# Operand sums of a Strassen-Winograd product made after the transposition instead of before it

### What is the reference?

```python
x  = x + einsum("bsc,cd->bsd", y_mix, w_out)            # output projection, residual
xn = rms_norm(x, norm_mlp_g)
hid = square(relu(einsum("bsd,df->bsf", xn, w_mlp_in)))  # 1024x1024 by 1024x4096, the large product
x  = x + einsum("bsf,fd->bsd", hid, w_mlp_out)
```

### Which lines change?

Tiles 4 to 7 are transposed whole (unit `b`, eight 128x128 blocks where it had four), and no sum is transposed any more. The sums t1 and t2 are made by VectorE with the transposed tile in PSUM as one operand, t3 and t4 by GpSimd (the last t3 by VectorE) in SBUF; for this ScalarE also copies each transposed tile 0 to 3 back to `ymix`. Units `u` and `v` read SBUF and pass ScalarE and VectorE without TensorE. P1 of the second column block now stands ahead of P2 of the first, and only one unit (the last `b`) is left among the products. P7 of block 0 waits for the last `v`, P3 of block 0 for the last `b`. Left out below are a semaphore's name and two waits that now count `xlo_done` instead of `tr_done`.

```diff
...
 PROD = ("P1", "P2", "P3", "P4", "P5", "P6", "P7")
-W1_HEAD = [("P1", 0), ("P2", 0), ("P1", 1), ("P2", 1), ("P6", 0), ("P5", 0), ("P7", 0)]
+W1_HEAD = [("P1", 0), ("P1", 1), ("P2", 0), ("P2", 1), ("P6", 0), ("P5", 0), ("P7", 0)]
 W1_ORDER = (W1_HEAD + [("P3", 0), ("P4", 0), ("P6", 1), ("P7", 1), ("P5", 1)]
...
-        UNITS_T = ([("x", t) for t in range(4)] + [("b", 4), ("b", 5), ("b", 6), ("u", 4), ("b", 7), ("u", 5), ("u", 6),
-                    ("u", 7), ("v", 4), ("v", 5), ("v", 6), ("v", 7)])
+        UNITS_T = ([("x", t) for t in range(4)] + [("b", t) for t in range(4, NT - 1)] + [("u", t) for t in range(4, NT)]
+                   + [("v", t) for t in range(4, NT)] + [("b", NT - 1)])
+        TURNED = [n for n, (kind, _) in enumerate(UNITS_T) if kind in "xb"]
         NPROD2 = NBLK * len(W2_ORDER)
         def unit_bank(n):
-            return (PT, SC)[n % 2]
+            return (PT, SC)[TURNED.index(n) % 2]
...
             if kind == "b":
-                return unit_bank(n)[:, 0:HALF].rearrange("p (k c) -> p k c", c=P)
-            return unit_bank(n)[:, :].rearrange("p (a k c) -> p a k c", a=2, c=P)
+                return unit_bank(n)[:, HALF:SEQ].rearrange("p (k c) -> p k c", c=P)
+            return ymix[:, t if kind == "u" else t - 4].rearrange("p (a k) c -> p a k c", a=2)
...
-            def t1234(q):
-                (xa, xb), (ya, yb) = parts(q), parts(4 + q)
-                pool.wait_ge(s["xs_done"], NT + 5 + q)
-                pool.wait_ge(s["tr_done"], NT + q + 1)
-                nc.gpsimd.tensor_tensor(xa, ya, xa, ALU.subtract).then_inc(s["tt_done"], 1)
-                pool.wait_ge(s["tt_done"], 4 * q + 1)
-                nc.gpsimd.tensor_tensor(ya, yb, ya, ALU.subtract).then_inc(s["tt_done"], 1)
-                pool.wait_ge(s["tr_done"], NT + UNITS_T.index(("b", 4 + q)) + 1)
-                pool.wait_ge(s["tt_done"], 4 * q + 2)
-                nc.gpsimd.tensor_tensor(yb, yb, xa, ALU.subtract).then_inc(s["tt_done"], 1)
-                pool.wait_ge(s["tt_done"], 4 * q + 3)
-                nc.gpsimd.tensor_tensor(xb, xb, yb, ALU.subtract).then_inc(s["tt_done"], 1)
+            def t3(q):
+                (xa, _), (_, yb) = parts(q), parts(4 + q)
+                pool.wait_ge(s["tt_done"], 2 * q + 2)
+                nc.gpsimd.tensor_tensor(xa, yb, xa, ALU.subtract).then_inc(s["tp_done"], 1)
+            def t4(q):
+                (_, xb), (_, yb) = parts(q), parts(4 + q)
+                pool.wait_ge(s["tt_done"], 2 * q + 2)
+                nc.gpsimd.tensor_tensor(xb, xb, yb, ALU.subtract).then_inc(s["tp_done"], 1)
             for n, (name, i) in enumerate(W1_ORDER):
                 if n < 3:
-                    t1234(n)
+                    t3(n)
+                    t4(n)
                 if (name, i) == ("P2", 1):
...
                     w1_sum(i, 3)
-                if (name, i) == ("P6", 0):
+                if (name, i) == ("P5", 0):
+                    t4(3)
                     w1_sum(0, 2)
+                if (name, i) == ("P7", 0):
                     w1_sum(0, 3)
-                if (name, i) == ("P5", 0):
                     w1_sum(1, 0)
...
             def unit_hi(n):
-                act.wait_ge(s["tr_done"], NT + n + 1)
-                if UNITS_T[n] == ("u", 4):
+                kind, t = UNITS_T[n]
+                if n in TURNED:
+                    act.wait_ge(s["tr_done"], NT + TURNED.index(n) + 1)
+                if kind == "b":
+                    act.wait_ge(s["tt_done"], 2 * (t - 3))
+                if kind == "u":
+                    act.wait_ge(s["tt_done"], 2 * (t - 3))
                     act.wait_ge(s["wlast_done"], 1)
-                act.activation(unit_out(n, HI), unit_in(n), ACT.Copy).then_inc(s["xhi_done"], 1)
+                if kind == "v":
+                    act.wait_ge(s["tp_done"], 2 * (t - 3))
+                op = act.activation(unit_out(n, HI), unit_in(n), ACT.Copy)
+                if kind == "x":
+                    op = act.activation(ymix[:, t], unit_in(n), ACT.Copy)
+                op.then_inc(s["xhi_done"], 1)
...
                     p1_copy(0)
+                    w1_hi(1)
                     w1_hi(2)
                     unit_hi(6)
+                    unit_hi(7)
                 act.wait_ge(s["hadd_done"], 2 * t + 2)
...
                     unit_hi(t - 1)
-                if t in (5, 6):
-                    w1_hi(t - 5)
-            for n, k in ((7, None), (8, 3), (9, None), (10, 4), (11, None), (12, 5), (13, None), (14, 6), (15, None)):
+                if t == 5:
+                    w1_hi(0)
+            unit_hi(8)
+            w1_hi(3)
+            unit_hi(9)
+            p1_copy(1)
+            unit_hi(10)
+            w1_hi(4)
+            w1_hi(5)
+            for n in range(11, 15):
                 unit_hi(n)
-                if n == 10:
-                    p1_copy(1)
-                if k is not None:
-                    w1_hi(k)
+            w1_hi(6)
+            unit_hi(15)
...
-            def t13(q):
-                (xa, xb), (ya, yb) = parts(q), parts(4 + q)
-                dve.wait_ge(s["xs_done"], NT + 5 + q)
-                dve.wait_ge(s["tr_done"], NT + q + 1)
-                dve.wait_ge(s["tt_done"], 4 * q)
-                vec.tensor_tensor(xa, ya, xa, ALU.subtract).then_inc(s["tt_done"], 1)
-                dve.wait_ge(s["tt_done"], 4 * q + 1)
-                vec.tensor_tensor(ya, yb, ya, ALU.subtract).then_inc(s["tt_done"], 1)
-            def t24(q, part):
-                (xa, xb), (ya, yb) = parts(q), parts(4 + q)
-                if part == 0:
-                    dve.wait_ge(s["tr_done"], NT + UNITS_T.index(("b", 4 + q)) + 1)
-                    dve.wait_ge(s["tt_done"], 4 * q + 2)
-                    vec.tensor_tensor(yb, yb, xa, ALU.subtract).then_inc(s["tt_done"], 1)
-                if part == 1:
-                    dve.wait_ge(s["tt_done"], 4 * q + 3)
-                    vec.tensor_tensor(xb, xb, yb, ALU.subtract).then_inc(s["tt_done"], 1)
+            def t12(q):
+                n = UNITS_T.index(("b", 4 + q))
+                (xa, _), (ya, yb) = parts(q), parts(4 + q)
+                dve.wait_ge(s["tr_done"], NT + TURNED.index(n) + 1)
+                dve.wait_ge(s["xhi_done"], NT + q + 1)
+                vec.tensor_tensor(ya, unit_bank(n)[:, 0:HALF], xa, ALU.subtract).then_inc(s["tt_done"], 1)
+                dve.wait_ge(s["tt_done"], 2 * q + 1)
+                vec.tensor_tensor(yb, unit_bank(n)[:, HALF:SEQ], ya, ALU.subtract).then_inc(s["tt_done"], 1)
+            def t3_last():
+                (xa, _), (_, yb) = parts(3), parts(7)
+                dve.wait_ge(s["tt_done"], 8)
+                dve.wait_ge(s["tp_done"], 6)
+                vec.tensor_tensor(xa, yb, xa, ALU.subtract).then_inc(s["tp_done"], 1)
             def residual(t):
                 dve.wait_ge(xr_in[t], 16)
                 for a in range(2):
                     if t == NT - 1 and a == 1:
+                        t12(2)
                         unit_lo(6)
...
                     ym_lo(t + 4)
+                if t == NT - 1:
+                    unit_lo(7)
                 h_scale(t)
+                if t in (5, 6):
+                    t12(t - 5)
                 if t < NT - 1:
                     unit_lo(t - 1)
-            for n in range(7, len(UNITS_T)):
+            unit_lo(8)
+            t12(3)
+            unit_lo(9)
+            unit_lo(10)
+            t3_last()
+            unit_lo(11)
+            unit_lo(12)
+            dve.wait_ge(s["xlo_done"], NT + UNITS_T.index(("v", 4)) + 1)
+            post(W1_AT[("P6", 0)])
+            for n in range(13, len(UNITS_T)):
                 unit_lo(n)
-                if n == 7:
-                    t13(3)
-                if n == 8:
-                    t24(3, 0)
-                if n == 10:
-                    t24(3, 1)
-                if n == 13:
-                    post(W1_AT[("P6", 0)])
+            dve.wait_ge(s["xlo_done"], NT + len(UNITS_T))
...
                 kind, t = UNITS_T[n]
-                bank = unit_bank(n)
-                if n >= 2:
-                    pe.wait_ge(s["xlo_done"], NT + n - 1)
-                if kind == "x" or kind == "b":
-                    pe.wait_ge(s["xs_done"], NT + t + 1)
-                    src = [ymix[:, t, k, :] for k in range(0 if kind == "x" else 4, KD)]
-                else:
-                    pe.wait_ge(s["tt_done"], 4 * (t - 4) + (3 if kind == "u" else 4))
-                    first, second = ((t - 4, 0), (t, 4)) if kind == "u" else ((t, 0), (t - 4, 4))
-                    src = [ymix[:, a, c + k, :] for a, c in (first, second) for k in range(4)]
-                for j, x_ in enumerate(src):
-                    last = nc.tensor.transpose(bank[:, j * P:(j + 1) * P], x_, ident[:, :])
+                bank, turn = unit_bank(n), TURNED.index(n)
+                if turn >= 2:
+                    pe.wait_ge(s["xlo_done"], NT + TURNED[turn - 2] + 1)
```

(31 more changed lines are left out.)

### What did one profiled run look like?

The page is one execution under the profiler, slowest core; times in us unless marked ns, Lnnn a source line. Parts: engine busy times, 40 slices in busy tenths (PEclk is TensorE's granted clock), DMA queues, the critical chain, the costliest instruction groups (busy, mean ns, idle before and its releaser), DMA issues.

```text
span 1122.0 us, 14684 instructions
## 1 busy us (share of the span) xinstructions
PE 1100.3 (98%) x5272; PEld 918.0 (82%) x5272; DVE 714.0 (64%) x899; ACT 538.9 (48%) x885; POOL 629.2 (56%) x368
## 2 busy tenths in 40 slices
PE   5999999999999999999999999999999999999998
PEld 5888888888888878887888888888878888888887
DVE  6677757767766785335435353534477767777798
ACT  6664665465476563225454545445453243333330
POOL 4322141230412030267778888787789697796992
PEclk9999999999999999999999999999999999999999
DMA  8311110120110514121464444444687435345324
GB/s 254 107 38 38 41 56 16 40 58 19 56 29 31 188 58 150 57 75 62 155 197 151 153 150 149 150 146 163 236 287 244 155 122 188 129 134 204 113 76 168
DMA packets 98511, 135.79 MB, mean 121 GB/s; under 512 B 8072, under 2 KB 52112, under 8 KB 98456
## 3 DMA queue, kind: packets, MB, share of 16 engines
q1 hardware_dynamic: 95104, 131.13, 34.9%
q10 hardware_dynamic: 3352, 3.94, 1.2%
HBM read 97.27 MB, written 39.34 MB: 122 GB/s over the span
## 4 chain that ended last, share of the span: by engine, by line
PE 93%; POOL 2%; DVE 2%; DMA 1%; ACT 1%; issue 1%; ACTq 0%; SPq 0%; POOLq 0%; DVEq 0%
PE PJ L1530 22%; PE PJ L1785 10%; PE SC L1785 9%; PE OS L1785 7%; PE PJ L1608 7%; PE PJ L1822 7%; PE SC L1822 7%; PE PT L1822 6%; PE OS L1822 6%; PE OS L1590 3%; PE PT L1577 2%; PE SC L1567 1%; PE SC L1566 1%; PE SC L1608 1%; DMA b<-in_w_mlp_out 1%
## 5 line engine op out<-in xcount | busy, mean ns | idle before, releaser
L1530 PE MATMUL PJ<-actT,wsl 128*128 128x512 f32 (+1 forms) x1176 | 298.2, 396 | 1.0 <-DVE actT L1012 0.9
L1530 PEld LDWEIGHTS PJ<-actT,wsl 128*128 128x128 f32 x1176 | 209.7, 190 | 38.9 <-DVE actT L1012 1.7
L614 POOL TENSOR_TENSOR ring<-b,ring 128x1024 fp32r<-128x1024 f32 x48 | 139.0, 2905 | 34.9 <-ACT ring L957 34.6
L1434 DVE TENSOR_TENSOR ring<-hraw,ring 128x1024 fp32r<-128x1024 f32 x56 | 148.8, 2693 | 3.5 <-ACT ring L952 3.5
L505 POOL CAST wsl<-raw 128x1024 fp32r<-128x1024 f32 x24 | 26.0, 1082 | 197.3 <-PE PJ L1530 164.5
L952 ACT ACTIVATE ring<-hraw 128x1024 fp32r<-128x1024 f32 x56 | 59.2, 1057 | 131.3 <-PE OS L1822 60.1
L1785 PE MATMUL OS<-actT,w1a 128*128 128x512 f32 x384 | 93.6, 391 | 0.8 <-ACT p1s L893 0.8
L731 ACT ACTIVATE prob<-prob,negm 128x640 f32<-128x640 f32 (+4 forms) x64 | 44.4, 694 | 90.8 <-DVE negm L1117 90.6
L1785 PEld LDWEIGHTS OS<-actT,w1a 128*128 128x128 f32 x384 | 71.6, 188 | 15.6 <-issue 1.2
L1822 PE MATMUL PJ<-ring 128*128 128x512 f32 x336 | 80.6, 390 | 2.1 <-POOL ring L614 2.1
L1822 PE MATMUL PT<-ring 128*128 128x512 f32 x336 | 80.8, 390 | 0.1
(11 more groups left out here) (195 smaller groups left out, 2189.0 us busy)
## 6 DMA issues: line engine op xcount, KB each, us to landing
hraw<-hidd SPq DMA_DIRECT2D x56, 512.0 KB, 3.7
w1r<-in_w_mlp_in SPq DMA_DIRECT2D x16, 1024.0 KB, 6.3
hidd<-hs SPq DMA_DIRECT2D x64, 256.0 KB, 2.0
b<-in_w_mlp_out SPq DMA_DIRECT2D x16, 1024.0 KB, 7.0
raw<-in_w_in SPq DMA_DIRECT2D x24, 512.0 KB, 3.8
hidd<-h SPq DMA_DIRECT2D x48, 256.0 KB, 2.3
xin<-in_x SPq DMA_DIRECT2D x8, 512.0 KB, 8.6
woraw<-in_w_out SPq DMA_DIRECT2D x8, 512.0 KB, 9.0
```

The source lines that it names most:

```text
L614: nc.gpsimd.tensor_tensor(duo(n)[1][LO], W2_SRC[name][:, 2 * d:2 * d + 2], duo(n)[1][HI].bitcast(F32), ALU.subtract).then_inc(s["wl2_done" ...
L1434: vec.tensor_tensor(duo(n)[0][LO], hraw[:, n % HRING], duo(n)[0][HI].bitcast(F32), ALU.subtract).then_inc(s["hl2_done"], 1)
L1530: last = mm(PJ[:, g % 2, cols], wsl[:, w % NSLOT, a, k], actT[:, b, k, c], start=(r == 0), stop=(r == 3 * KD - 1))
```

### How fast was the old version?

| what | value |
|---|---|
| time, median of 3 runs | 1124.91 us (1124.46 to 1125.86) |
| profiled execution: own time, span | 1123.81 us, 1122.0 us |
| busy: TensorE (PE) | 1100.3 us, 98% |
| busy: VectorE (DVE), GpSimd (POOL), ScalarE (ACT) | 714.0 us, 629.2 us, 538.9 us |
| chain of waits that ended last | PE 93%, POOL 2%, DVE 2% |
| transposes of the entry (L1752) | 112, first at 431.0 us, last at 519.7 us |
| start of the first unit behind the output projection | 498.84 us |

### What was predicted before the run?

TensorE was taken to bound the entry: 7.0 us gross gain less 3.8 us of losses leaves 3.2, taken as 3.5 us since the last pair's sums leave the transposes' path. Predicted: 1121.4 us, range 1119.3 to 1123.9 us.

### Faster or slower?

About level: a run takes 0.22% more time than it did.

The changed kernel takes 1127.20 us (median of 12 runs, 1126.11 to 1129.44), against 1124.99 us before (12 runs, 1123.51 to 1126.52): the ratio is 1.0022, with a 95% interval of 1.0015 to 1.0030. It is slower by 0.2%, where 0.3% less was forecast.

What follows compares the result with a forecast made beforehand.

Steps and rivals of the forecast that it cites:

- gain of 7.0 us: In the entry on TensorE: 4.7 us of transposes, 0.8 us of interruptions and 1.5 us of vanishing waits, before losses.
- 1.5 of old waits: In TensorE's list: the waits of 0.77 us for a PSUM bank and 0.78 us for the copy of P1 should vanish.
- losses of 3.8 us: New TensorE waits in the entry: about 2.5 us before P2 of block 1, 0.8 at P5, about 0.5 from GpSimd at P3.
- 48 transposes and their interruptions: On TensorE: 6 units' worth of transposes fewer, 4.7 us, and eight interruptions of near 0.1 us each gone, 0.8 us.
- TensorE's list bounds the entry: The list runs almost without a gap, so what leaves it and new waits count: 7.0 us gained, 3.8 us lost.
- A wait of 2.5 us for P2 of block 1: GpSimd's weight chain ends 8.7 us after the projection; TensorE needs only 6.2 us before it, so about 2.5 us opens.
- 0.8 us at P5: P5 must wait for VectorE's sum over P6; the last transposes filled 0.8 of 1.03 us there, and now nothing does.
- 0.5 us at P3: GpSimd may be late by about 0.5 us with the low part of P3, since a sum moves into its chain.
- The strongest way to the other side: VectorE, reading six sums from PSUM, and GpSimd slow each other; low parts late, 9 us of waits, 1127.0 us; slower 0.05.

### Why was the prediction wrong?

The forecast was 1121.4 us, 3.5 us less; the change made the kernel 2.2 us slower (1127.20 us against 1124.99). In the terms of its sum, for the stretch from the output projection to P3, called the entry here: the forecast set a gain of 7.0 us (5.5 of work on TensorE, 1.5 of old waits) against losses of 3.8 us, and the traces give a gain of 6.9 us (5.1 and 1.8) against losses of 8.4 us (6.7 of new waits, 1.7 of a slower clock). The losses are the term that failed.

**The main cause.** The sums of the activations are now in SBUF, so VectorE's low parts of them read two operands from SBUF, where before one came from PSUM; and GpSimd, which makes a t4 and the weight parts in the same microseconds, reads two SBUF operands as well. They slow each other: where both run without a pause, VectorE's low part goes from 1.22 us to about 2.26 (two in 4.53 us) and GpSimd's operation from 1.29 to 2.25, which is close to one after the other (1.22 + 1.29 = 2.51). The twelve operations of GpSimd between the projection and P3's weights took 20.5 us, against 15.5 us when none was slowed, 5.0 us more. P3 waits for these, and P5 for VectorE's sum over P6, which stands behind the slowed low parts; so the shorter list of TensorE waits there. With nothing changed but where VectorE reads its first operand (old data from PSUM for the units v), the changed kernel took 1124.12 us instead of 1127.20 and was faster than before, ratio 0.9983 (0.9974 to 0.9993). With the low parts of u and the last t3 relieved in the same way it took 1123.39 us, so 3.8 of the 5.8 us between forecast and measurement went with the slowdown. Undoing the new order of the weights on top of that gave 1120.12 us, though the order alone had given nothing. These kernels read old data in place of the sums: they price the slowdown and are no finished remedy.

The Trainium skill states it in "SBUF — State Buffer", section "Who interferes with whom": "A DVE instruction with two SBUF inputs contends with a GpSimd instruction that reads SBUF", and one with at most one SBUF input, outside the two-port modes (which `tensor_tensor` does not have), does not. The trace agrees on both sides: 1.23 us beside a busy GpSimd with an operand in PSUM, up to 2.3 us with both in SBUF.

The kernel before had shown it already, in VectorE's own sums of the last pair. The timelines of VectorE and of POOL of that kernel:
```profile
510.35 1.76 DVE L1367 TENSOR_TENSOR ymix<-ymix 128x512 f32<-128x512 f32 x1
512.96 1.23 DVE L1321 TENSOR_TENSOR xt<-SC,xt 128x1024 fp32r<-128x1024 f32 x1 [0.85 <-ACT xt L872]
```
```profile
511.52 1.74 POOL L541 TENSOR_TENSOR wsum<-w1r 128x512 f32<-128x512 f32 x1
513.22 1.29 POOL L541 TENSOR_TENSOR wsum<-w1r,wsum 128x512 f32<-128x512 f32 x1
```
512 elements from two SBUF operands took 1.76 us on VectorE, twice as many with one operand in PSUM 1.23 us; GpSimd beside the first needed 1.74 us, and 1.29 beside the second. Such a slow line of GpSimd (1.72 us) was among those that the forecast used, which took its length as it stood.

**Step by step.**
- *48 transposes and their interruptions, 5.5 us less work on TensorE.* About right. From the projection to P3, less the waits and the 1.7 us of slow clock, there is 18.5 us of work, against 24.9 us before; three larger tile units ahead of the projection's end take 1.3 us of the 6.4 back (0.79 instead of 0.35 us each). Net 5.1 us.
- *TensorE's list bounds the entry, so what leaves it is gained, less 3.8 us of new waits.* Wrong, and the step that failed: VectorE and GpSimd, slowed by each other, set the starts of P5 and P3. With 48 transposes put back on TensorE, in the waits and read by nobody, P3 started 26.96 us behind the projection instead of 26.91, and the ratio to before was 1.0023 instead of 1.0022: their removal was worth nothing in this schedule. Even in the kernel before, leaving 48 transposes out gave 1122.80 us, 2.5 of the 4.7 us that they take.
- *A wait of 2.5 us for P2 of block 1.* It came, 2.30 us. GpSimd's sums were named as its reason; there is a second one that the forecast missed, since both P2 share a weight slot and now follow each other directly, so that ScalarE may write the second only when the first is over. With GpSimd at its full pace the wait stayed at 2.30 us, and with the old order as well it was 1.41.
- *0.8 us at P5 and 0.5 us at P3* (the latter worked out from no row). These were 2.66 and 1.42 us, and P6 waited 0.33 us. VectorE's 0.69 us sum over P6 was priced as if VectorE were free, but it stood behind two slowed low parts. With those of v relieved, P5 waited 0.93 us.
- *The clock.* It was not in the forecast. Behind the wait of 2.66 us the granted clock went to 0.50, and P5 took 4.41 us instead of 2.72. With the waits filled by transposes there was no fall, and P3 started no sooner: in this entry the fall only used time in which TensorE would have waited for VectorE and GpSimd (0.85 and 0.82 us). The Trainium skill, "TensorE: Matmul & The Clock Gate", part 1, has the array's clock halved after idling; the 0.50 behind this wait agrees, though behind the wait of 2.30 us ahead of P2 of block 1 the clock stayed at 1.00.
- *The strongest way to the other side.* It named the right pair, VectorE and GpSimd slowing each other, with 9 us of losses (8.4 measured) and 1127.0 us, and a slower kernel got a chance of 0.05. It was put to PSUM reads, though, and these are not slowed: VectorE's new sums with one operand in PSUM take 0.69 us beside a busy GpSimd. That its number came so near is in part luck.

P3's start is counted from the first instruction behind the projection, in the profiled execution; the time is the median of the runs. Each group of runs had its own runs of the kernel before beside it, with medians of 1124.99, 1125.30 and 1125.03 us, and the ratios above are to those.

| kernel | P3 behind the projection, us | time, us |
|---|---|---|
| before | 26.74 | 1124.99 |
| before, 48 transposes left out | 24.15 | 1122.80 |
| changed | 26.91 | 1127.20 |
| changed, 48 transposes as filler | 26.96 | 1127.82 |
| changed, old order of weights | 26.78 | 1127.80 |
| changed, low parts of v from PSUM | 23.80 | 1124.12 |
| changed, low parts of u, v and t3 from PSUM | 22.78 | 1123.39 |
| the same and the old order of weights | 21.27 | 1120.12 |

The changed kernels spend 1.3 us more ahead of the projection's end, so the entry as a whole lost 1.5 us (26.91 + 1.3 less 26.74). The other 0.7 us of the 2.2 are not settled. The traces show falls of the clock at two places that the change does not touch, the first products of the output projection (around 400 us) and of the second MLP product (around 833 us); the profiled execution of the changed kernel had both, that of before none, and they make about 3.0 of the 4.2 us between the two spans. Runs of the kernel before with a mean clock of 1.000, 0.998 and 0.997 took about 1123.6, 1125.2 and 1127.6 us; the changed kernel's twelve runs all had 0.997 or 0.995, the fall behind P5's wait counted in. The kernel with the 48 transposes as filler has no fall in the entry and can be compared at equal mean clock: it took 2.0 us more than the kernel before at 1.000 (one run), 1.9 at 0.998 and 0.7 at 0.997. Six of its ten runs had 0.997, against two of the 30 runs of the kernel before beside it. So at the two higher clocks most of the loss is there, and falls outside the entry seem to come more often with the change; why they would stays open.

### What carries over to other kernels?

Before work is taken off the busiest engine, follow the starts of the next few products in the trace and ask which other list would set them next; where waits of 0.3 to 0.8 us already stood between its instructions, about half of the saving came out (2.5 of 4.7 us). When an operand moves from PSUM to SBUF, count how many SBUF operands VectorE's instruction then has, and whether GpSimd works at the same time: here that took VectorE's instruction from 1.22 to 2.26 us and GpSimd's from 1.29 to 2.25. An operation of one engine that takes 1.72 us in one line and 1.29 in another, on the same shape, is a question to answer before the forecast is made.

### What was new about the hardware?

- The slowdown depends on where the operands lie: VectorE with two SBUF operands of 1024 fp32 took 1.23 us with GpSimd idle and 2.26 us in a run of GpSimd's operations on SBUF, which took 2.25 instead of 1.29. With one operand in PSUM VectorE took 1.17 to 1.23 us either way, and GpSimd beside it 1.27 to 1.31.
- In these rows the one that started second paid: a low part of VectorE begun 0.16 us ahead of a sum of GpSimd kept its 1.22 us and the sum took 2.21; begun 0.72 us after an operation of GpSimd, which kept its 1.27 us, two low parts took 2.76 us, where two take 2.34 with one operand in PSUM.
- Starting such VectorE work 1.7 us earlier behind the projection gained nothing, since it only overlapped more of GpSimd's: the two took 4.34 us instead of 2.76.
- A fall of TensorE's clock (one product took 4.41 us instead of 2.72) cost nothing where a product behind it waited for another engine anyway: P3 started 26.91 us behind the projection with the fall and 26.96 us without it.
